# A hybrid state-space, attention and expert block: the state coefficients move from B to C, B's blocks are laid out by the host, two pairs of states share one set of matrix products

**Profile.** One profiled execution on the slowest core, in us unless ns is written; L12 is line 12 of the kernel. 1 busy time (PEld: TensorE's weight loads), 2 busy tenths in 40 slices (PEclk: granted clock), 3 DMA queues, 4 the chain that ended last, 5 costly groups with the idle time before them and its releaser, 6 DMA issues.

```text
span 1158.0 us, 17087 instructions
## 1 busy us (share of the span) xinstructions
PE 1122.6 (97%) x6970; PEld 491.0 (42%) x6970; DVE 442.8 (38%) x952; ACT 140.9 (12%) x313; POOL 105.1 (9%) x142
## 2 busy tenths in 40 slices
PE   8999999999999999999999999999999999999996
PEld 6657788544333333333333333333333333333332
DVE  7857668263222333332222322222222222222224
ACT  3222240231000000000000000000000000000002
POOL 6496810000000000000000000000000000000000
PEclk9999999999999999999999999999999999999999
DMA  9983389999999999999999999999999999999994
GB/s 385 393 305 102 101 335 400 421 349 422 423 427 434 428 428 430 431 430 430 430 434 429 429 432 430 431 425 431 431 430 431 430 431 432 431 431 426 427 424 202
DMA packets 39839, 459.46 MB, mean 397 GB/s; under 512 B 3732, under 2 KB 4248, under 8 KB 16120
## 3 DMA queue, kind: packets, MB, share of 16 engines
q1 hardware_dynamic: 39088, 458.09, 94.3%
q10 hardware_dynamic: 712, 0.81, 0.2%
HBM read 457.83 MB, written 1.05 MB: 396 GB/s over the span
## 4 chain that ended last, share of the span: by engine, by line
PE 78%; DMA 18%; DVE 1%; ACT 1%; issue 1%; SPq 1%; DVEq 0%
PE ps L1086 30%; PE ps L1133 17%; DMA ring<-in_w_gu 16%; PE ps L662 5%; PE ps L1054 4%; PE ps L998 3%; PE ps L847 2%; PE ps L659 2%; PE ps L1110 2%; PE ps L865 2%; DMA ring<-in_first 1%; PE ps L830 1%; PE ps L922 1%; PE ps L623 1%; PE ps L629 1%; PE ps L1118 1%
## 5 line engine op out<-in xcount | busy, mean ns | idle before, releaser
L1086 PE MATMUL ps<-ring,zone 128*64 128x512 f32 x1024 | 227.0, 595 | 9.6 <-DMA ring<-in_w_gu 9.6
L1133 PE MATMUL ps<-ring,tmp 128*64 128x512 f32 x1012 | 224.2, 594 | 10.4 <-ACT tmp L1363 10.4
L1086 PE MATMUL ps<-zone 128*64 128x512 f32 x1024 | 227.2, 595 | 1.3 <-DMA zone<-in_w_gu 1.2
L1854 DVE TENSOR_TENSOR x_tok<-x_tok,ps 128x512 f32<-128x512 f32 x128 | 81.9, 681 | 261.4 <-PE ps L1054 260.1
L1086 PEld LDWEIGHTS ps<-ring,zone 128*64 128x64 f32 x1024 | 70.7, 137 | 161.6 <-issue 143.5
L1133 PEld LDWEIGHTS ps<-ring,tmp 128*64 128x64 f32 x1012 | 83.2, 137 | 130.7 <-issue 130.7
L1086 PEld LDWEIGHTS ps<-zone 128*64 128x64 f32 x1024 | 70.7, 137 | 154.1 <-issue 146.9
L1360 ACT ACTIVATE tmp<-hT 128x256 f32<-128x256 f32 x64 | 23.9, 417 | 722.8 <-DVE hT L1869 722.8
L1869 DVE TENSOR_SCALAR hT<-ps 128x256 f32<-128x256 f32 x64 | 24.2, 419 | 189.9 <-PE ps L1086 189.9
L1848 DVE TENSOR_TENSOR tmp<-ps,zone 128x512 f32<-128x512 f32 x32 | 22.1, 691 | 162.8 <-PE ps L1133 162.8
L1054 PE MATMUL ps<-tmp,xn_tok 64*128 64x512 f32 x248 | 70.0, 641 | 0.0
(11 more groups left out here) (339 smaller groups left out, 889.5 us busy)
## 6 DMA issues: line engine op xcount, KB each, us to landing
ring<-in_w_down SPq DMA_DIRECT2D x60, 2048.0 KB, 17.8
zone<-in_w_gu SPq DMA_DIRECT2D x23, 4096.0 KB, 26.9
ring<-in_w_gu SPq DMA_DIRECT2D x23, 4096.0 KB, 29.2
zone<-in_w_gu SPq DMA_DIRECT2D x14, 2048.0 KB, 13.1
ring<-in_w_gu SPq DMA_DIRECT2D x13, 2048.0 KB, 14.1
ring<-in_w_ada SPq DMA_DIRECT2D x16, 1024.0 KB, 13.1
ring<-in_w_in SPq DMA_DIRECT2D x12, 1024.0 KB, 14.6
ring<-in_w_gu SPq DMA_DIRECT2D x10, 1024.0 KB, 9.5
```

The source lines that it names most:

```text
L1086: last = mm(ps[CAP * h:CAP * h + CAP, b, :], hg[:, 2 * j + kk, :], w[:, kk, D * b + 512 * h:D * b + 512 * h + 512], start=False, stop=(j = ...
L1133: last = mm(ps[CAP * h:CAP * h + CAP, 3, :], actT[:, q, j, :], row[:, 512 * h:512 * h + 512], start=False, stop=(j == DN_PIECES - 1 and q ...
L1854: V.tensor_tensor(x_tok[:, t, 512 * h:512 * h + 512], x_tok[:, t, 512 * h:512 * h + 512], ps[:, bank + h, :], ALU.add).then_inc(S["comb_ad ...
```

**Starting point.**

- median of three runs: 1161.6 us
- the profiled execution: its own time: 1159.92 us
- its span, first to last instruction: 1158.0 us
- TensorE busy: 1122.6 us (97%)
- VectorE, ScalarE, GpSimd busy: 442.8, 140.9, 105.1 us
- read from HBM: 457.83 MB, 396 GB/s over the span

**Reference program.**

```python
abar_r = mag * jnp.cos(li * dt)
abar_i = mag * jnp.sin(li * dt)
coef_r = ((abar_r - 1.0) * lr + abar_i * li) / den
coef_i = (abar_i * lr - (abar_r - 1.0) * li) / den
bbar_r = coef_r[..., None] * br - coef_i[..., None] * bi
bbar_i = coef_r[..., None] * bi + coef_i[..., None] * br
bu_r = jnp.einsum('bsgc,gpc->bsgp', uf, bbar_r)
bu_i = jnp.einsum('bsgc,gpc->bsgp', uf, bbar_i)
...
_, _, xr, xi = lax.associative_scan(combine, (a_r, a_i, bu_r, bu_i), axis=1)
y = (jnp.einsum('gcp,bsgp->bsgc', c_re.astype(f32), xr)
     - jnp.einsum('gcp,bsgp->bsgc', c_im.astype(f32), xi))
```

**Modification.**

- The host lays B out as zero-padded, transposed blocks, so its transfer (now 512 KB) fills `BT` itself. VectorE's, ScalarE's and TensorE's work on B is gone.
- `weighted_c` on VectorE multiplies C with the coefficients and changes the sign: six operations of 128x512 on SBUF, behind the signal `phases` and ahead of `recurrence(0)`. ScalarE's change of sign is gone.
- `b_u` takes several pairs. The first call has pairs 0 and 1: eight products on row groups 0, 32, 64 and 96 in turn, results of pair 0 in banks 4 and 5, of pair 1 in 6 and 7.

The diff, with some surroundings and the lists of semaphores left out:

```diff
@@ -111,7 +111,12 @@
-    return np.concatenate([b[0].reshape(ST, 2, N, C).transpose(1, 2, 0, 3).reshape(P, ST * C) for b in (b_re, b_im)], axis=1)
+    out = np.zeros((4, 2, C, 2, KW, 2, N), np.float32)
+    for r, w in enumerate((b_re, b_im)):
+        w = w[0].reshape(KW, 4, 2, N, C)
+        for q in range(2):
+            out[:, q, :, r, :, q, :] = w[:, :, q].transpose(1, 3, 0, 2)
+    return out.reshape(P, 2 * KW * P)
@@ -218,18 +223,11 @@
-    def b_sum(r):
-        return tmp[:, r, 0:T].rearrange("p (s c) -> p s c", s=ST)
-
-    b_in = kT.rearrange("p m t -> p (m t)")[:, 0:512].rearrange("p (r s c) -> p r s c", r=2, s=ST)
     work = gbT.rearrange("p m t -> p (m t)")[:, 0:10 * ST].rearrange("p (j s) -> p j s", s=ST)
...
         return sprm[:, j, :] if j < 5 else work[:, j - 5, :]
-
-    blk = z.rearrange("p b r n -> p (b r n)")
-    Bblk = blk[:, 0:1024].rearrange("p (r s q c) -> p r s q c", r=2, s=ST, q=2)
@@ -374,6 +371,7 @@
     TURN_BANK = (2, 0)
+    BU_BANK = (4, 6, 4, 4, 4, 4, 4, 4)
     MOD_BANK = {1: 6, 2: 2}
@@ -459,7 +457,7 @@
             sp.dma_start(cst[:, 0:C_ALL], const[:, :]).then_inc(S["const_in"], 16)
-            sp.dma_start(b_in.rearrange("p r s c -> p (r s c)"), b_laid[:, :]).then_inc(S["const_in"], 16)
+            sp.dma_start(BT.rearrange("p r m n -> p (r m n)"), b_laid[:, :]).then_inc(S["const_in"], 16)
             sp.dma_start(CT.rearrange("p r m n -> p (r m n)"), c_laid[:, :]).then_inc(S["const_in"], 16)
@@ -664,27 +662,27 @@
-            def b_u(j):
-
-                if j == 0:
+            def b_u(*pairs):
+
+                if pairs[0] == 0:
                     pe.wait_ge(S["proj_sb"], 1)
-                    pe.wait_ge(S["BT_sb"], 1)
+                    pe.wait_ge(S["const_in"], 48)
                 else:
-                    pe.wait_ge(S["scanned"], 4 * j)
+                    pe.wait_ge(S["scanned"], 4 * pairs[0])
                 for r in range(2):
-                    for q in range(2):
-                        s = 2 * j + q
-                        a = 32 * (s % 4)
-                        last = mm(ps[:, 4 + q, T * r:T * r + T], BT[a:a + 32, r, s // 4, :], uT[a:a + 32, s // 4, :],
-                                  start=True, stop=True, skip_group_check=True)
-                last.then_inc(S["bu_up"], 1)
+                    for j in pairs:
+                        for q in range(2):
+                            s = 2 * j + q
+                            a = 32 * (s % 4)
+                            last = mm(ps[:, BU_BANK[j] + q, T * r:T * r + T], BT[a:a + 32, r, s // 4, :], uT[a:a + 32, s // 4, :],
+                                      start=True, stop=True, skip_group_check=True)
+                last.then_inc(S["bu_up"], len(pairs))
...
                 if m == 0:
-                    pe.wait_ge(S["const_in"], 48)
-                    pe.wait_ge(S["c_set"], 1)
+                    pe.wait_ge(S["c_set"], 2)
                 else:
@@ -693,16 +691,6 @@
                 last.then_inc(S["xs_read"], 1)
-
-            def b_columns():
-
-                pe.wait_ge(S["mod1_sb"], 4)
-                for r in range(2):
-                    pe.wait_ge(S["Bblk_set"], 2 * r + 2)
-                    for m in range(KW):
-                        last = nc.tensor.transpose(ps[:, 6 + r, P * m:P * m + P],
-                                                   Bblk[:, r, 4 * m:4 * m + 4].rearrange("p s q c -> p (s q c)"), ident)
-                last.then_inc(S["BT_up"], 1)
@@ -767,13 +755,11 @@
             proj(2, 0)
-            b_columns()
             turned_columns(0)
             proj(2, 1, (0,))
-            b_u(0)
+            b_u(0, 1)
             proj(2, 1, (1, 2, 3))
             proj(3, 0)
-            b_u(1)
             turned_columns(1)
@@ -1260,16 +1246,7 @@
             projected(0, uT)
-            act.wait_ge(S["const_in"], 48)
-            nc.scalar.activation(CT[:, 1], CT[:, 1], ACT.Copy, scale=-1.0).then_inc(S["c_set"], 1)
-            for r in range(2):
-                act.wait_ge(S["Bsum_set"], r + 1)
-                for q in range(2):
-                    nc.scalar.activation(Bblk[:, r, :, q, :], b_sum(r), ACT.Copy,
-                                         scale=cst[:, C_MB + q:C_MB + q + 1]).then_inc(S["Bblk_set"], 1)
             projected(1, q_tok)
-            act.wait_ge(S["BT_up"], 1)
-            nc.scalar.copy(BT[:, :, :, :].rearrange("p r m n -> p (r m n)"), ps[:, 6:8, :].rearrange("p b n -> p (b n)")).then_inc(S["BT_sb"], 1)
             turned(0)
@@ -1541,15 +1518,19 @@
-            dve.wait_ge(S["const_in"], 48)
-            cr = sprm[:, 3, :].unsqueeze(2).to_broadcast([P, ST, C])
-            ci = sprm[:, 4, :].unsqueeze(2).to_broadcast([P, ST, C])
-            t0, t1 = (tmp[:, j, T:2 * T].rearrange("p (s c) -> p s c", s=ST) for j in range(2))
-            for r in range(2):
-                link(V.tensor_tensor(t0, b_in[:, r], cr, ALU.mult))
-                link(V.tensor_tensor(t1, b_in[:, 1 - r], ci, ALU.mult))
-                V.tensor_tensor(b_sum(r), t0, t1, ALU.subtract if r == 0 else ALU.add).then_inc(S["Bsum_set"], 1)
-                dve.wait_ge(S["Bsum_set"], r + 1)
+            def weighted_c():
+
+                cr, ci = (sprm[:, j, :].unsqueeze(2).to_broadcast([P, ST, 2 * C]) for j in (3, 4))
+                c0, c1 = (CT[:, r].rearrange("p m (s c) -> p (m s) c", s=4) for r in range(2))
+                t0, t1 = (tmp[:, r, :].rearrange("p (s c) -> p s c", s=ST) for r in range(2))
+                link(V.tensor_tensor(t0, c1, ci, ALU.mult))
+                link(V.tensor_tensor(t1, c0, ci, ALU.mult))
+                link(V.tensor_tensor(c0, c0, cr, ALU.mult))
+                link(V.tensor_tensor(c1, c1, cr, ALU.mult))
+                V.tensor_tensor(c0, c0, t0, ALU.subtract).then_inc(S["c_set"], 1)
+                V.scalar_tensor_tensor(c1, t1, -1.0, c1, ALU.mult, ALU.subtract).then_inc(S["c_set"], 1)
+                dve.wait_ge(S["c_set"], 2)
+
             def rotary(n):
@@ -1565,16 +1546,17 @@
             double(V, link, T // 2, slice(0, ST // 4), (ptmp, probs))
-            dve.wait_ge(S["Bblk_set"], 4)
+            dve.wait_ge(S["const_in"], 48)
             rotary(0)
...
             V.engine_nop().then_inc(S["phases"], 1)
+            weighted_c()
...
                 cs, sn = ecos[:, 2 * j:2 * j + 2, :], esin[:, 2 * j:2 * j + 2, :]
-                br, bi = (ps[:, 4:6, T * r:T * r + T] for r in range(2))
+                br, bi = (ps[:, BU_BANK[j]:BU_BANK[j] + 2, T * r:T * r + T] for r in range(2))
                 t0, t1 = (tmp[:, r, :].rearrange("p (s t) -> p s t", s=2) for r in range(2))
...
                 dve.wait_ge(S["bu_up"], j + 1)
```

More of the change, by code:

```diff
@@ L279, in build @@
     shift_set = sem("shift_set")
-    names = """x_in const_in head_in late_in gfin_in out_stored ones_set cond_set sprm_sb Bblk_set
-        BT_up BT_sb c_set phases modrow_sb modT_up mod1_sb sq1 xn1 xT_up
+    names = """x_in const_in head_in late_in gfin_in out_stored ones_set cond_set sprm_sb c_set phases modrow_sb modT_up mod1_sb sq1 xn1 xT_up
         hD_sb hA_sb proj_sb bu_up scanned xs_set xs_read rotated turned_up turned_sb sc_up negmax expd probs
@@ L288, in build @@
         x_split scale1_set turn turned row_max sqsum2 lnD lnA lnP
-        cond_half u_up biased_scale ada_used Bsum_set mask_set phase_hi scale2_set hgl_up hgl_sb sums_set""".split()
+        cond_half u_up biased_scale ada_used mask_set phase_hi scale2_set hgl_up hgl_sb sums_set""".split()
     S = {n: sem(n) for n in names}
```

**Predicted.** The prediction took TensorE to pace the mixer and transfers the tail. The gain of 1.93 us was spent in a stall of 2.1, leaving +0.2 on the median of 1161.6: 1161.8, range 1159.3 to 1164.3.

**After the run.** About level: a run takes 0.18% more time than it did.

The changed kernel takes 1162.8 us (median of 12 runs, 1160.06 to 1164.8), the kernel before, in the same study, 1160.3 (12 runs, 1159.24 to 1162.45): a ratio of 1.0018, 95% interval 1.001 to 1.0025. By the ratio that is 2.1 us slower (1.2 to 2.9).

The account below looks back on a forecast made before the run.

Parts of the forecast that it names:

- What is taken from TensorE: Mixer: B's transposes go (0.87 us) and the second b_u joins the first (1.06 us), 1.93 us gained at most.
- the stall: TensorE waits 2.1 us for VectorE's rotation of k, ahead of the transposes of k, spending the gain.
- What is taken from the others, at nothing: VectorE's and ScalarE's removed operations gain nothing; B's larger transfer costs 0.7 us at most, expected hidden.
- the covers: VectorE's idle before the rotation of q, growing to some 5.4 us, and its later need of constants hide these changes.
- The six operations in turns: VectorE's six on C alternate with GpSimd's doubling on SBUF; five turns take 7.45 us, ending at 66.1.
- The six fit: Rival: no or few turns, the six fit VectorE's idle of 4.40 us; -1.9 us, 1159.7; chance 17%.
- worse turns: Rival: the six take up to 67.9, the rotation of k ends at 76.9 to 78.1; +2.0, 1163.6; chance 11%.
- The clock falls in the stall: Rival: TensorE's clock drops to 1.2 GHz for half of a projection of seven; +3.5, 1165.3; chance 5%.
- The sum: Whole kernel: the change is +0.2 us, between -0.3 and +1.5, carried to the median of 1161.6, giving 1161.8.
- +0.2 is the sum: The transposes of k start at 75.65 against 75.47, taken as the whole change of time, +0.2 us.
- a shift is carried to the end one for one: TensorE earlier by d in the mixer starts the weight stream, which paces the tail, earlier by d; scale taken as one.

Follow-up runs that it names:

- e1: The changed kernel with VectorE's six operations on C moved ahead of the rotation of q: -1.0 us against before (-2.1 to -0.1).
- e7: The kernel before with a second transfer of B's 256 KB, ahead of C's: -0.5 us against before (-1.6 to +0.7).
- e8: The changed kernel measured again, no edit: ratio 1.0008 to before, +0.9 us (-0.1 to +2.1).
- e12: The changed kernel with eight small unread products at the start of TensorE's stream: +0.7 us against before (-0.3 to +1.9).

**Why the prediction was right in the mixer and short of the whole.**

*What is taken from TensorE.* Right. The sixteen take 1.08, against 1.06 forecast; with the stall away (e1) the whole gain appears, 2.02 forecast as 1.93 (A less before's).

*What is taken from the others, at nothing.* Right as to the covers: the idle before the rotation of q grew to 6.18 us (5.4 forecast, and 0.7 of later start), and the larger transfer shows no cost (e7). Unseen was that taking instructions from a stream can itself cost something: TensorE's shorter stream moved a packet of code, by the account above its own, onto ScalarE's issues.

*The six operations in turns.* Right: the five turns take 7.42 us (59.35 to 66.77), forecast as 7.45. They end at 66.77, or 66.1 with the later start taken off, as forecast. The rotation of k ends at 76.22, or 75.5 so, against 75.6; the stall is 2.08 against 2.1. "The six fit" and "worse turns" fall: no turn was lost twice, and c_x kept 1.4 us (92.17 to 93.59), forecast as 1.6.

*The clock falls in the stall.* This was mis-weighed: a chance of 5%, argued from waits of up to 1.5 us that left the clock alone, and a price of 3.5 us. It is a matter of the execution rather than yes or no: the stall of 2.07 cost 1.70 us in e8's profile, half of that price, and nothing in the first, and executions of a low mean clock are more frequent with the stall (0.60 against 0.24). A wait of 1.5 us was no evidence for one of 2.1; the forecast noted that its stall was the longer, and should have given the rival more.

*The sum.* +0.2 in the mixer (A), +0.8 for the issue (D 14.98 against 14.18; +0.5 in e8), about +0.6 for the clock on average, an estimate: +1.6. The kernel's two measurements are 2.1 (1.2 to 2.9) and 0.9 (-0.1 to 2.1), 1.5 in the middle. The step that failed is "+0.2 is the sum": 1.4 of some 1.6 us came from terms that it lacked, one as a rival priced at 5%, the other unseen. The runs bear the sum out one by one: without the stall -1.1 (measured -1.0), without stall and issue -2.3 (-2.3), without the issue alone (e12) +0.2 and the clock's 0.6 (+0.7). That a shift is carried to the end one for one, which no row of before could show, is what these pairs say, each with an interval of about 1 us to either side. The range of the forecast held; that its middle came so close is the luck told above.

**What to carry to other kernels.**

Put elementwise work on SBUF into an engine's idle time only after asking what the other engine does there: the same six operations took 4.2 us at 46 us and delayed nothing, and took 8.1 us at 58 and held TensorE for 2.1. Count a stall of TensorE above what the trace has shown harmless as a risk to its clock, with its price at the lower level. And keep issues of transfers behind, not ahead of, the work that others wait for.

**What the runs showed of the hardware that was not expected.**

- An issue of a transfer by ScalarE that begins while a packet of instruction code is moving ends 0.39 to 0.41 us after the packet, and so takes 0.5 to 0.9 us longer (eight profiles); eight small products 150 us earlier in TensorE's stream move the packet by more than 5 us and take the cost away (e12).
- Behind the same stall of 2.07 to 2.10 us the granted clock stays at 1.00 in one execution and falls to 0.50 in another of the same kernel.
- GpSimd pays for the turns too: its products take 1.37 to 1.43 beside VectorE's, 1.04 alone.
